# A triangular inverse on the tensor engine: 64x64 blocks replaced by compact 32x32 blocks, four row groups instead of two

**Profiler page.** One profiled execution on the slowest core, in us unless ns is written; L12 is line 12 of the kernel. 1 busy time (PEld: TensorE's weight loads), 2 busy tenths in 40 slices (PEclk: granted clock), 3 DMA queues, 4 the chain that ended last, 5 costly groups with the idle time before them and its releaser, 6 DMA issues.

```text
span 806.5 us, 13892 instructions
## 1 busy us (share of the span) xinstructions
PE 795.7 (99%) x5418; PEld 686.4 (85%) x5418; DVE 567.3 (70%) x746; ACT 472.8 (59%) x1061; POOL 207.3 (26%) x200
## 2 busy tenths in 40 slices
PE   7999999999999999999999999999999999999998
PEld 6999888888888878888899998888888888788886
DVE  6678779877476586676665887887856744957763
ACT  6868576666474554354467777664856646443541
POOL 1254103225042022321023611411441500316100
PEclk9999999999999999999999999999999999999999
DMA  8666355535554335465565563545444443554551
GB/s 239 216 201 199 124 157 158 155 109 155 131 158 132 116 120 187 127 194 174 153 202 168 173 199 112 160 156 157 132 130 131 131 133 106 177 175 143 183 182 53
DMA packets 73047, 125.17 MB, mean 155 GB/s; under 512 B 9757, under 2 KB 17047, under 8 KB 72983
## 3 DMA queue, kind: packets, MB, share of 16 engines
q1 hardware_dynamic: 72560, 124.23, 50.6%
q10 hardware_dynamic: 423, 0.06, 0.1%
HBM read 122.16 MB, written 1.05 MB: 153 GB/s over the span
## 4 chain that ended last, share of the span: by engine, by line
PE 93%; DVE 3%; ACT 2%; DMA 1%; issue 0%; SPq 0%; ACTq 0%; DVEq 0%
PE bank L766 22%; PE bank L768 22%; PE bank L767 22%; PE bank L748 3%; PE bank L750 3%; PE bank L749 3%; PE bank L857 2%; DVE w_lo L1432 2%; PE bank L976 2%; PE bank L910 1%; PE bank L987 1%; PE bank L796 1%; PE bank L871 1%; PE bank L985 1%; PE bank L887 1%; PE bank L878 1%
## 5 line engine op out<-in xcount | busy, mean ns | idle before, releaser
L1432 DVE TENSOR_TENSOR w_lo<-raw,w_hi 128x1024 fp32r<-128x1024 f32 (+4 forms) x240 | 301.9, 1289 | 94.2 <-ACT w_hi L1112 92.2
L1112 ACT ACTIVATE w_hi<-raw 128x1024 fp32r<-128x1024 f32 (+4 forms) x239 | 235.0, 1018 | 83.9 <-PE bank L768 73.9
L766 PE MATMUL bank<-w_hi,hT 128*128 128x512 f32 (+2 forms) x704 | 277.7, 394 | 3.0 <-DVE z L1442 2.6
L768 PE MATMUL bank<-w_hi,hT 128*128 128x512 f32 (+2 forms) x704 | 270.9, 385 | 0.0
L767 PE MATMUL bank<-w_lo,hT 128*128 128x512 f32 (+2 forms) x704 | 270.7, 385 | 0.0
L766 PEld LDWEIGHTS bank<-w_hi,hT 128*128 128x128 f32 x704 | 132.8, 189 | 28.3 <-DVE z L1442 3.0
L768 PEld LDWEIGHTS bank<-w_hi,hT 128*128 128x128 f32 x704 | 132.7, 188 | 25.5
L767 PEld LDWEIGHTS bank<-w_lo,hT 128*128 128x128 f32 x704 | 133.0, 189 | 22.9
L1855 POOL TENSOR_TENSOR sm<-sm,tab 128x8 f32<-128x8 f32 (+3 forms) x46 | 59.4, 1291 | 186.0 <-ACT dn L1307 78.9
L1367 ACT ACTIVATE at<-at,sm 128x128 f32<-128x128 f32 (+1 forms) x64 | 29.6, 464 | 51.2 <-DVE sm L1699 29.5
L748 PE MATMUL bank<-hT,w_hi 128*128 128x256 f32 x192 | 54.9, 286 | 0.0
(11 more groups left out here) (227 smaller groups left out, 1034.5 us busy)
## 6 DMA issues: line engine op xcount, KB each, us to landing
raw<-in_w_in SPq DMA_DIRECT2D x168, 512.0 KB, 4.2
raw<-in_w_branch SPq DMA_DIRECT2D x24, 512.0 KB, 4.4
raw<-in_w_out SPq DMA_DIRECT2D x16, 512.0 KB, 3.4
raw<-in_w_in SPq DMA_DIRECT2D x8, 384.0 KB, 5.5
raw<-in_w_in SPq DMA_DIRECT2D x8, 320.0 KB, 4.5
raw<-in_mla_w_kv_b SPq DMA_DIRECT2D x8, 256.0 KB, 2.8
raw<-in_mla_w_q_b SPq DMA_DIRECT2D x4, 384.0 KB, 3.3
xs<-in_x SPq DMA_DIRECT2D x2, 512.0 KB, 5.8
```

Of the source, the lines that this page charges most:

```text
L766: mm(o, src[0][:, a, tok], hi[:, k, :], start=starts and p == k == 0, stop=False)
L768: last = mm(o, src[1][:, a, tok], hi[:, k, :], start=False, stop=ends(u, p) and k == k1 - k0 - 1)
L1112: av(view(w_hi, q % SPLIT, k1 - k0, n), view(raw, q % RAW, k1 - k0, n), ACT.Copy).then_inc(hi_done, 1)
L1432: tt(view(w_lo, q % SPLIT, k1 - k0, n), view(raw, q % RAW, k1 - k0, n), view(w_hi, q % SPLIT, k1 - k0, n).bitcast(F32), ALU.subtract).then ...
```

**Starting point.**

| what | value |
|---|---|
| median of 3 runs | 808.62 us (808.62 to 808.91) |
| profiled execution | 808.66 us, span 806.5 us, granted clock 1.00 |
| PE (TensorE matmul) busy | 795.7 us, 99% of the span |
| PEld (weight load, overlaps PE) busy | 686.4 us, 85% |
| DVE (VectorE) busy | 567.3 us, 70% |
| ACT (ScalarE) busy | 472.8 us, 59% |
| POOL (GpSimd) busy | 207.3 us, 26% |

**Reference program.**

```python
decay = jnp.exp(jnp.where(incl, gc[..., :, None] - gc[..., None, :], -jnp.inf))
k_beta = k * beta[..., None]
lower = jnp.where(strict, jnp.einsum('bhncd,bhnmd->bhncm', k_beta, k) * decay, 0.0)
rhs = jnp.concatenate([v * beta[..., None], k_beta * jnp.exp(gc)[..., None]], axis=-1)
sol = lax.linalg.triangular_solve(lower + jnp.eye(C, dtype=lower.dtype), rhs, left_side=True, lower=True)
u, w = sol[..., :dv], sol[..., dv:]
```

**Modification.** Instead of one 64x64 matrix per chunk and head, T, its transpose, X, U and the masked U hold only the two diagonal 32x32 blocks, stored compactly: 32 partitions each, 32 columns. Levels 1 to 16 act within these blocks: a `dn_X` step is 32 products of 32x32 with 32 columns, issued so that four in a row lie on the four groups of 32 partitions; a `dn_TX` step from the second level on is 64 such products into one bank, subtracted by one VectorE instruction. The last level, 32, takes only the lower left block: 16 products of 32x32 in `dn_X` and 16 in `dn_TX`, across row groups. Two steps are added: `dn_Uc` (ScalarE, four copies that make U compact) and `dn_wide` (ScalarE, four copies of the finished blocks into the 64x64 transposed inverse, and two VectorE memsets). The masked U is half as wide. Per layer there are 176 products in `dn_X` and 304 in `dn_TX`.

```diff
-    put(24, ("ahead",), ("dn_kkE",), ("dn_qkE",))
+    put(24, ("ahead",), ("dn_kkE",), ("dn_Uc",), ("dn_qkE",))
...
+    put(28 + 2 * LAST, ("dn_wide",))
...
     if k == "dn_TX":
-        return [3, 2] if 0 < a[0] < len(LEVELS) - 1 else [3]
+        return [3]
...
-        d_Us, d_T = chunked(1, 0), chunked(1, 1)
+        d_Us, d_Uc = compact(1, 0, 0), compact(1, 0, 1)
+        d_T, d_Tt, d_both = compact(1, 1, 0), compact(1, 1, 1), compact(1, 1, 0, 2)
...
+            def by_rows(b, k, product):
+
+                for n in range(NT * H):
+                    for q in range(P // SUB):
+                        r = slice(q * SUB, (q + 1) * SUB)
+                        last = product(ps[b][r, (k * NT * H + n) * SUB:(k * NT * H + n + 1) * SUB], n, r)
+                return last
+
+            def across(b, product):
+
+                for n in range(NT * H):
+                    for c in range(2):
+                        lo, hi = half_rows(c, 0), half_rows(c, 1)
+                        last = product(ps[b][:, n * SUB:(n + 1) * SUB], n, lo, hi)
+                return last
...
-                blocks(step, layer, 0, lambda o, t, h, c, r: mm(o, d_Us[r, t, h, :], const("ident_c")[r, :] if s == 0 else d_T[r, t, h, :],
-                                                                start=True, stop=True))
+                if s > LAST:
+                    last = across(b, lambda o, n, lo, hi: mm(o[hi, :], U_n[lo, n, SUB:CH], d_T[lo, n, :], start=True, stop=True))
+                else:
+                    last = by_rows(b, 0, lambda o, n, r: mm(o, d_Us[r, n, :], const("ident_c")[r, :] if s == 0 else d_T[r, n, :], start=True, stop=True))
...
-                if len(banks(step)) == 2:
-                    blocks(step, layer, 0, lambda o, t, h, c, r: mm(o, d_TT[r, t, h, :], X[r, t, h, :], start=True, stop=True))
-                blocks(step, layer, len(banks(step)) - 1,
-                       lambda o, t, h, c, r: mm(o, X[r, t, h, :], const("ident_c")[r, :] if s == 0 else d_TT[r, t, h, :], start=True, stop=True))
+                if s > LAST:
+                    last = across(b, lambda o, n, lo, hi: mm(o[lo, :], X[hi, n, :], d_Tt[hi, n, :], start=True, stop=True))
+                elif s == 0:
+                    last = by_rows(b, 0, lambda o, n, r: mm(o, X[r, n, :], const("ident_c")[r, :], start=True, stop=True))
+                else:
+                    by_rows(b, 0, lambda o, n, r: mm(o, d_Tt[r, n, :], X[r, n, :], start=True, stop=True))
+                    last = by_rows(b, 1, lambda o, n, r: mm(o, X[r, n, :], d_Tt[r, n, :], start=True, stop=True))
...
+            def dn_wide(step, layer):
+
+                act.wait_ge(*taken(("dn_TX", LAST), layer))
+                for c in range(2):
+                    for i in range(2):
+                        r = half_rows(c, i)
+                        last = act.copy(TT_n[r, :, i * SUB:(i + 1) * SUB], d_Tt[r])
+                last.then_inc(part("scalar", step), 1)
...
+                elif s <= LAST:
+                    last = tt(d_both, d_both, small_bank(b, 2), ALU.subtract)
...
-                tt(d_Us.rearrange("p t h c -> p (t h) c"), d_U.rearrange("p t h c -> p (t h) c"),
-                   const(f"levelT{LEVELS[s]}").unsqueeze(1).broadcast_to([P, NT * H, CH]), ALU.mult).then_inc(part("gpsimd", step), 1)
+                tt(d_Us, d_Uc, const(f"levelT{LEVELS[s]}").unsqueeze(1).broadcast_to([P, NT * H, SUB]), ALU.mult).then_inc(part("gpsimd", step), 1)
```

More of the change, by code:

```diff
@@ L47 @@
 LEVELS = (1, 2, 4, 8, 16, 32)
+LAST = len(LEVELS) - 2
+SUB = 32
 PIECES = 2
@@ L145, in step_table @@
         put(26 + 2 * s, ("dn_X", s))
-        put(27 + 2 * s, *([("dn_M", s + 1)] if s < len(LEVELS) - 1 else [("dn_kd",)]), *([("dn_T1",)] if s == 0 else []), ("dn_TX", s))
+        put(27 + 2 * s, *([("dn_M", s + 1)] if s < LAST else [("dn_kd",)] if s == LAST + 1 else []), *([("dn_T1",)] if s == 0 else []), ("dn_TX", s))
+    put(28 + 2 * LAST, ("dn_wide",))
     put(38, ("dn_u", 0), ("dn_u", 1))
@@ L324 @@
                   ("inv_n", GROUPS), ("inv_d", 1), ("inv_hd", 1), ("inv_rope", 1), ("eps", 1), ("eps_hd", 1), ("half", 1), ("q_scale", 1),
-                  ("qk_scale", 1), ("power", 1), ("chunk", 2), ("one", 1), ("tri", P), ("same", P), ("not_tri", CH), ("ident_c", CH),
-                  *[(f"levelT{s}", CH) for s in LEVELS], ("mask_m", 2 * P), ("mask_0", 2 * P), *[(f"mask_{a}", P) for a in APART]):
+                  ("qk_scale", 1), ("power", 1), ("chunk", 2), ("one", 1), ("tri", P), ("same", P), ("not_tri", CH), ("ident_c", SUB),
+                  *[(f"levelT{s}", SUB) for s in LEVELS[:-1]], ("mask_m", 2 * P), ("mask_0", 2 * P), *[(f"mask_{a}", P) for a in APART]):
     TAB[_name] = (_at, _n)
@@ L357, in shape_tables @@
     put("not_tri", np.where(pc <= jc, 0.0, NEG))
-    put("ident_c", pc == jc)
+    ps_, js = i % SUB, np.arange(SUB)[None, :]
+    put("ident_c", ps_ == js)
     def level(s, r, c):
         return (r // (2 * s) == c // (2 * s)) & (r // s % 2 == 1) & (c // s % 2 == 0)
-    for s in LEVELS:
-        put(f"levelT{s}", level(s, jc, pc))
+    for s in LEVELS[:-1]:
+        put(f"levelT{s}", level(s, js, ps_))
     for a, prev in (("m", j >= 0 * i), (0, j >= i)):
@@ L434, in hybrid_trunk, with compact, half_rows @@
         vb = dnbuf(9)
-        d_Dt, X = chunked(0, 0), chunked(0, 1)
-        d_Us, d_T = chunked(1, 0), chunked(1, 1)
+        def compact(i, j, k, n=1):
+            a = i * NT * W + j * NT * H * CH + k * NT * H * SUB
+            return dn[:, a:a + n * NT * H * SUB].rearrange("p (b c) -> p b c", c=SUB)
+        d_Dt, X = chunked(0, 0), compact(0, 1, 0)
+        d_Us, d_Uc = compact(1, 0, 0), compact(1, 0, 1)
+        d_T, d_Tt, d_both = compact(1, 1, 0), compact(1, 1, 1), compact(1, 1, 0, 2)
         d_U, Aqk = chunked(2, 0), chunked(2, 1)
         d_TT = chunked(3, 0)
+        U_n, TT_n = (v.rearrange("p t h c -> p (t h) c") for v in (d_U, d_TT))
         wT, vnew = dnbuf(1), dnbuf(5)
         wT_c = wT.rearrange("p t (h c i) -> p (t h) c i", h=H, c=2)
+        def half_rows(c, i):
+            return slice(c * CH + i * SUB, c * CH + (i + 1) * SUB)
         def columns(i, j):
@@ L965, in dn_qk @@
                 blocks(step, layer, 0, lambda o, t, h, c, r: mm(o, chunk_of(kT, t, h, c), chunk_of(qT, t, h, c), start=True, stop=True))
+            def by_rows(b, k, product):
[10 more added lines that the diff above has]
+                return last
             def dn_X(step, layer):
                 s = step[1]
-                pe.wait_ge(*after("gpsimd", ("dn_M", s), layer))
+                b = banks(step)[0]
+                if s <= LAST:
+                    pe.wait_ge(*after("gpsimd", ("dn_M", s), layer))
                 if layer == s == 0:
@@ L974, in dn_X @@
                 elif s > 1:
-                    pe.wait_ge(*taken(("dn_TX", s - 1), layer, 0))
-                blocks(step, layer, 0, lambda o, t, h, c, r: mm(o, d_Us[r, t, h, :], const("ident_c")[r, :] if s == 0 else d_T[r, t, h, :],
-                                                                start=True, stop=True))
+                    pe.wait_ge(*taken(("dn_TX", s - 1), layer))
+                pe.wait_ge(*free(step, layer))
+                if s > LAST:
+                    last = across(b, lambda o, n, lo, hi: mm(o[hi, :], U_n[lo, n, SUB:CH], d_T[lo, n, :], start=True, stop=True))
+                else:
+                    last = by_rows(b, 0, lambda o, n, r: mm(o, d_Us[r, n, :], const("ident_c")[r, :] if s == 0 else d_T[r, n, :], start=True, stop=True))
+                last.then_inc(bank_full[b], 1)
             def dn_TX(step, layer):
                 s = step[1]
+                b = banks(step)[0]
                 pe.wait_ge(*taken(("dn_X", s), layer))
                 if s > 0:
-                    pe.wait_ge(*taken(("dn_TX", s - 1), layer, int(s > 1)))
-                if len(banks(step)) == 2:
-                    blocks(step, layer, 0, lambda o, t, h, c, r: mm(o, d_TT[r, t, h, :], X[r, t, h, :], start=True, stop=True))
-                blocks(step, layer, len(banks(step)) - 1,
-                       lambda o, t, h, c, r: mm(o, X[r, t, h, :], const("ident_c")[r, :] if s == 0 else d_TT[r, t, h, :], start=True, stop=True))
+                    pe.wait_ge(*taken(("dn_TX", s - 1), layer))
+                pe.wait_ge(*free(step, layer))
+                if s > LAST:
[5 more added lines that the diff above has]
+                    last = by_rows(b, 1, lambda o, n, r: mm(o, X[r, n, :], d_Tt[r, n, :], start=True, stop=True))
+                last.then_inc(bank_full[b], 1)
             def dn_u(step, layer):
@@ L991, in dn_u @@
                 wait_taken(step, layer, ("dn_bT", 2, t))
-                pe.wait_ge(*taken(("dn_TX", len(LEVELS) - 1), layer))
+                pe.wait_ge(*taken(("dn_TX", LAST + 1), layer))
+                pe.wait_ge(*after("scalar", ("dn_wide",), layer))
+                pe.wait_ge(*after("vector", ("dn_wide",), layer))
```

(55 more changed lines are left out.)

**Effect.** Change in run time: -1.3%.

| what | before | after |
|---|---|---|
| median | 808.62 us | 797.81 us (797.55 to 798.17, 4 runs) |
| ratio, 95% interval | | 0.9867 [0.9852, 0.9881] |
| profiled execution, span | 808.66, 806.5 us | 797.55, 795.6 us |
| PE busy | 795.7 us, x5418 | 784.5 us, x6314 |
| PEld busy | 686.4 us | 674.9 us |

What follows compares the result with a forecast made beforehand. The prediction took TensorE to bound the kernel: the inverse's small products fall from 34.3 to 28.8 us on its stream, 5.5 us less, so 808.6 falls to about 803; it predicted 803.5 us, range 800.5 to 821.

Steps and rivals of the forecast that it cites:

- What bounds the kernel: Whole kernel: TensorE carries 93% of the chain of waits, so its stream's time on the inverse's small products counts.
- That products on different parts of the array overlap: Inverse on TensorE: two 64x64 products on different array halves already overlap, 34 ns a record where half the columns give 55.
- The size of a small record: Inverse on TensorE: 34 ns per 64x64 record before, 15 ns per 32x32 record after; 34.3 us falls to 28.8.
- 6 to 7 ns on top: Each small record on TensorE: extra above 55/2 ns, assumed to remain for 32-column records, 7 ns becoming 14.
- One price for all products: Inverse after the change: all 960 products, two records each, priced at 15 ns a record, 28.8 us in all.
- The rival, a floor that does not shrink with the columns: TensorE's weight load and matmul issue: 25 ns a record, inverse 48 us, kernel about 822; no separate chance, slower overall 0.42.
- That the ScalarE copies would not show: Between weight products: added ScalarE copies should not show; smaller risk, compact copies and last level add a microsecond or two.
- That the shorter steps of the other engines would not show: Inverse's steps between weight products, a unit apart: shorter VectorE and GpSimd work should not show in the time.

**Why the time fell by twice what was predicted.**

**The cause.** The kernel is 10.8 us faster (808.62 to 797.81 us) because TensorE issues the 32x32 products of the inverse so that four in a row use four groups of 32 partitions, and these overlap a little over threefold (26.4 ns a record alone, 8.4 ns four in turn). A record costs the stream 8.4 ns in place of 29 ns for one of 64x64. With 960 products instead of 512 the stream is still 12.7 us shorter; waits for ScalarE, caused by the change's own copies, took back 1.8 us (1.6 us came back when the copies were moved to GpSimd). The order alone shows it: with all eight products of one row group issued in succession the same kernel took 836.5 us and 26.4 ns a record, with two row groups in alternation 805.77 us and 13.8 ns (one run each). Products on different row groups also write different output partitions here, and no run tells which of the two lets them overlap.

**What bounds the kernel: right.** The prediction said that the small products sit on TensorE's stream and that the time they take there is what counts. The span moved with the starts of TensorE's groups, to 0.1 us per layer once the ScalarE waits are counted.

**That products on different parts of the array overlap: right in kind.** The prediction read it from 34 ns a 64x64 record against 110 ns for a full one. Four row groups give 26.4/8.4, a factor of 3.1. The Trainium skill, "TensorE: Matmul & The Clock Gate", section "Measured speedup vs the span model", has 3.07 for four row tiles with 512 columns; this trace agrees, with only 32 columns.

**The size of a small record: wrong, and this is the step that failed.** The prediction divided the distance from a group of 64x64 products to the full group behind it, 1.08 us, by 32 records, called what lay above half of 55 ns "6 to 7 ns on top" of every record, added it whole to the quarter-size records (7 ns each with four side by side) and rounded 14 up to 15 ns. But 0.15 us of each group is its end, the change to full 128x128 products, paid once however many records it has. In a step with two groups of the same kind the first takes 0.93 us, 29 ns a record. On top of 110/2/2 = 27.5 ns remain 1.5 ns, and 110/4/4 = 6.9 plus 1.5 gives the 8.4 ns measured. With this the sum would have been: before, 1024 records x 29 ns + 24 ends x 0.15 us = 33.3 us; after, 1792 x 8.4 ns + 128 x 14.7 ns + 24 x 0.15 us = 20.5 us; 12.8 us less, where 5.5 were forecast; with the waits for ScalarE taken off, 11.0 against the 10.8 measured. Both the forecast gain and the lower end of the range, 800.5 us, came out too timid.

**One price for all products: wrong too, in a small term.** The last level's 64 products alternate between two row groups and cost 14.7 ns a record, close to the 15 assumed for all.

**The rival, a floor that does not shrink with the columns: did not happen.** This was the prediction's way to a slower kernel, put at 25 ns a record and 822 us. The Trainium skill states such a floor ("TensorE: Matmul & The Clock Gate", section "Wait — 56ns, not 53.3ns?": start to start never below about 25 ns). The measurement decides: over four row groups the starts are 8.4 ns apart. On one row group they are 26.4 ns apart, which that floor would also give; no run here separates it from the array time of a 32-column record.

**That the ScalarE copies would not show: wrong.** The prediction granted a microsecond or two as a risk and left it out of the sum; the trace shows 1.8. Four copies of 32x256 run 1.65 us at the worst place, behind a wait of 1.89 us for VectorE, and the copy that TensorE needs comes behind them in ScalarE's order: 0.41 and 0.50 us lost per layer. With the copies moved to GpSimd the kernel took 796.21 us and both waits were gone.

**That the shorter steps of the other engines would not show: right as far as tested.** Doing the masks of GpSimd and the scalings of VectorE twice cost 2.4 us, all of it one wait for a mask of 3.40 us; a milder version with 3.04 us cost 1.6. Both lead to 2.2 us as the length that is still free, and the mask before the change took 2.29 us, so its halving was worth at most 0.2 us in all. VectorE's subtractions, also shortened by the change, were not lengthened again, so for them this is not shown.

**What to carry to other kernels.**

Price a small product by the distance of starts within a run of its own kind, and keep the cost of entering and leaving such a run as a separate term per group; dividing a whole group by its records mixes the two and misprices any change of count. Products with few rows should be issued so that neighbours lie on different row groups: the loop order alone was worth 38.7 us here. With it the smaller blocks gained 10.8 us, with two row groups in turn 2.8 us, and with one row group at a time they lost 27.9 us. A new copy on an engine with spare time is free only if nothing urgent stands behind it in that engine's order, so look at what the engine does next and not at its share.

**What the runs showed of the hardware.**

- A float32 32x32 record with its weight load costs 26.4 ns on one row group, 13.8 on two and 8.4 on four in turn, while the duration of one matmul record stays at 191 to 194 ns in all three.
- Between large products and a group of small ones the weight loads idle 0.35 us, before and after the change alike, and the end of a group costs 0.15 us more. The Trainium skill, "TensorEngine Tiling (Array Packing)", section "Key Properties", says that a change of tiling mode drains the engine; these gaps agree with it, though no run here isolates the cause. Twelve such groups per layer stand in both kernels.
- Small products that hardly overlap can be followed by a lower granted clock: with one row group at a time, the clock read 0.58 in the 3.6 us behind one group of 3.5 us, with large products 0.43 us apart instead of 0.23. It fell so behind five of eight such groups. The busy share said nothing of it, TensorE was busy all the time. The same number of products over four or over two row groups kept 1.00.
- GpSimd's mask of 128x256 took 0.74 us at most levels and 1.73 us at the second, where VectorE was making weight parts at the same time. With the masks doubled, the one at the fifth level, which met such work too, took 2.44 us against 1.56 to 1.58 at the other levels; but in the changed kernel the fifth mask overlapped a weight part in its second half and took 0.75 us. The cause was not tested.
